# State update of a chunkwise mLSTM layer: one 128x258 fp32 matmul for each pair of heads instead of two column-tiled 128x129 ones, with the chunk loop of TensorE rolled up

## The diff under test

TensorE now multiplies the pair's 128 columns of weighted keys (both heads) by the pair's 258 columns of v in one matmul, which writes 128 partitions x 258 columns: the two diagonal blocks are the heads' sums, the two others are not used. VectorE updates each head's block by itself, on 64 partitions, with two operations instead of one, so the counter `state_done` goes up by 64 instead of 32 in each half; every `update_state` now has the wait for the outputs. The loop over chunks in TensorE's program is written as two hardware loops (chunks 1 to 3 and 5 to 7) with chunks 0 and 4 outside; before, all eight were in the program text.

```diff
--- before.py
+++ after.py
@@ -1263,12 +1263,13 @@
 
                 def update_state(c, g):
 
-                    if g % 2 == 0:
-                        dve.wait_ge(n_done, h * 16 + c * 2 + g // 2 + 1)
+                    dve.wait_ge(n_done, h * 16 + c * 2 + g // 2 + 1)
                     dve.wait_ge(upd_done, h * 32 + c * 4 + g + 1)
-                    nc.vector.scalar_tensor_tensor(out=state[:, g, :], in0=state[:, g, :], scalar=dec[:, g:g + 1],
-                                                   in1=ps[:, 3 - g % 2, 0:VW],
-                                                   op0=ALU.mult, op1=ALU.add).then_inc(state_done, 1)
+                    for a in range(2):
+                        r = slice(64 * a, 64 * a + 64)
+                        nc.vector.scalar_tensor_tensor(out=state[r, g, :], in0=state[r, g, :], scalar=dec[r, g:g + 1],
+                                                       in1=ps[r, 3 - g % 2, VW * a:VW * a + VW],
+                                                       op0=ALU.mult, op1=ALU.add).then_inc(state_done, 1)
 
                 def head_scale_a(c):
 
@@ -1726,7 +1727,7 @@
 
                     now = bass.ds(c * P, P)
 
-                    pe.wait_ge(state_done, past(h * 32 + c * 4))
+                    pe.wait_ge(state_done, past(h * 64 + c * 8))
                     for g in range(4):
 
                         pair = pick[:, :, :].rearrange("p h c -> p (h c)")[:, 2 * g * P + DQK:2 * g * P + DQK + P]
@@ -1765,12 +1766,10 @@
                         pe.wait_ge(dec_done, h * 8 + c + 1)
                     else:
 
-                        pe.wait_ge(state_done, past(h * 32 + c * 4 + (g - 1)))
-
-                    for a in range(2):
-                        last = pe.matmul(ps[64 * a:64 * a + 64, 3 - g % 2, 0:VW], kw[:, 2 * g + a, :],
-                                         v1[:, c, 2 * g + a, :], start=True, stop=True, skip_group_check=True)
-                    last.then_inc(upd_done, 1)
+                        pe.wait_ge(state_done, past(h * 64 + c * 8 + 2 * (g - 1)))
+
+                    pe.matmul(ps[:, 3 - g % 2, 0:2 * VW], kw[:, 2 * g:2 * g + 2, :], v1[:, c, 2 * g:2 * g + 2, :],
+                              start=True, stop=True).then_inc(upd_done, 1)
 
                 def outputs(c, q):
 
@@ -1822,7 +1821,7 @@
                     if v_before:
                         turn_v(c * 2 + (V_BLOCKS - 1), 1)
                     beside(c, 0, 0, 3, v_before, v_beside)
-                    if c in (0, TILES // 2):
+                    if isinstance(c, int):
 
                         pe.wait_ge(v_kept, past(h * 16 + c * 2 + V_BLOCKS))
                     state_sum(c, 0)
@@ -1848,8 +1847,12 @@
                 pe.wait_ge(colt_kept, h + 1)
                 pe.wait_ge(const_pool, CONST_SET)
                 pe.wait_ge(const_dve, 2)
-                for c in range(TILES):
-                    chunk(c, c == 0, c <= TILES // 2, c < TILES // 2)
+                chunk(0, True, True, True)
+                with pe.Fori(1, TILES // 2) as c:
+                    chunk(c, False, True, True)
+                chunk(TILES // 2, False, True, False)
+                with pe.Fori(TILES // 2 + 1, TILES) as c:
+                    chunk(c, False, False, False)
 
                 def o_unit(j, s, is_first):
                     pe.wait_ge(split_lo, past(h * SP_ + j * 2 + (OB + s + 1)))
@@ -1894,7 +1897,7 @@
                     turn_rows(xn2[i % 2], 4 + 2 * (i % 2), turned2)
 
 
-                pe.wait_ge(state_done, past(h * 32 + 32))
+                pe.wait_ge(state_done, past(h * 64 + 64))
                 pe.wait_ge(ht_kept, past(h * 8 + 8))
                 pe.wait_ge(wolo_done, h * 4 + 2)
                 for i in range(TILES):
```

## What the kernel has to compute

```python
def mlstm_mixer(u, w_in, b_if, norm_g, w_out):
    q, k, v, o_pre, if_pre = jnp.split(u @ w_in, [nq, 2 * nq, 2 * nq + nv, 2 * nq + 2 * nv], axis=-1)
    ...
    def step(carry, inp):                     # one chunk of positions
        c_st, n_st, m_st = carry
        qc, kc, vc, li, lf = inp
        ...
        scores = jnp.einsum('bhtd,bhsd->bhts', qc, kc) * jnp.exp(log_d - m_t[..., None])
        num = w_inter[..., None] * jnp.einsum('bhtd,bhde->bhte', qc, c_st) + jnp.einsum('bhts,bhse->bhte', scores, vc)
        den = w_inter * jnp.einsum('bhtd,bhd->bht', qc, n_st) + jnp.sum(scores, axis=-1)
        h = num / jnp.maximum(jnp.abs(den), jnp.exp(-m_t))[..., None]
        ...
        w_k = jnp.exp(log_w - m_new[..., None])[..., None] * kc
        c_st = decay[..., None, None] * c_st + jnp.einsum('bhsd,bhse->bhde', w_k, vc)
        n_st = decay[..., None] * n_st + jnp.sum(w_k, axis=2)
        return (c_st, n_st, m_new), h
    ...
    return (h * jax.nn.sigmoid(o_pre)) @ w_out
```

## The kernel as it stood

| what | value |
|---|---|
| median of 3 runs | 2254.42 us (2253.76 to 2257.32) |
| the profiled execution | 2257.32 us, span 2255.7 us |
| mean granted TensorE clock | 0.988 of full speed |
| TensorE matmul busy | 2180.0 us, 97% of the span |
| TensorE weight load busy | 1801.1 us, 80% |
| VectorE busy | 1315.4 us, 58% |
| ScalarE busy | 896.3 us, 40% |
| GpSimd busy | 221.1 us, 10% |
| chain that ended last, by engine | TensorE 89%, VectorE 4%, ScalarE 2%, issue 2% |

### One profiled run, no edit

One profiled execution on the slowest core, in us unless ns is written; L12 is line 12 of the kernel. 1 busy time (PEld: TensorE's weight loads), 2 busy tenths in 40 slices (PEclk: granted clock), 3 DMA queues, 4 the chain that ended last, 5 costly groups with the idle time before them and its releaser, 6 DMA issues.

```text
span 2255.7 us, 29520 instructions
## 1 busy us (share of the span) xinstructions
PE 2180.0 (97%) x10504; PEld 1801.1 (80%) x10520; DVE 1315.4 (58%) x1990; ACT 896.3 (40%) x1552; POOL 221.1 (10%) x291
## 2 busy tenths in 40 slices
PE   7999999969999999999999999999699999999997
PEld 6888888858888888788888888888588888887886
DVE  6325665366757565578651366644775656566764
ACT  5223455244333333345432344543433333333442
POOL 2000110041101010100010001000510101010000
PEclk9999999989999999999999999999899999999999
DMA  4112125113232324763421211331233232356442
GB/s 141 56 56 57 47 66 178 75 56 112 99 112 98 111 93 146 276 226 113 146 75 38 74 49 56 120 142 57 64 112 111 93 111 98 105 189 232 149 132 89
DMA packets 215329, 245.79 MB, mean 109 GB/s; under 512 B 12096, under 2 KB 159552, under 8 KB 215232
## 3 DMA queue, kind: packets, MB, share of 16 engines
q1 hardware_dynamic: 193792, 170.55, 24.8%
q0 software_dynamic: 21440, 73.94, 8.6%
HBM read 187.31 MB, written 57.15 MB: 108 GB/s over the span
## 4 chain that ended last, share of the span: by engine, by line
PE 89%; DVE 4%; ACT 2%; issue 2%; DMA 1%; POOL 1%; SPq 0%; DVEq 0%; POOLq 0%; ACTq 0%
PE ps L1938 12%; PE ps L1941 12%; PE ps L1940 12%; PE ps L1625 8%; PE ps L1627 8%; PE ps L1626 8%; PE ps L1978 6%; PE ps L1980 6%; PE ps L1982 6%; PE ps L1612 2%; PE ps L1610 2%; PE ps L1611 2%; PE ps L1794 2%; DMA g_in<-ops_hbm 1%; PE ps L1789 1%
## 5 line engine op out<-in xcount | busy, mean ns | idle before, releaser
L1413 DVE TENSOR_TENSOR ring<-raw_f,ring 128x512 fp32r<-128x512 f32 x308 | 215.7, 701 | 188.3 <-ACT ring L912 187.0
L1625 PE MATMUL ps<-u_lo,wp_hi 128*128 128x512 f32 x768 | 307.2, 400 | 1.4 <-DVE wp_lo L1096 1.1
L1627 PE MATMUL ps<-u_hi,wp_lo 128*128 128x512 f32 x768 | 300.6, 391 | 0.0
L1626 PE MATMUL ps<-u_hi,wp_hi 128*128 128x512 f32 x768 | 300.0, 391 | 0.0
L912 ACT CAST ring<-raw_f 128x512 fp32r<-128x512 f32 x308 | 191.1, 622 | 259.1 <-PE ps L1941 194.1
L1938 PE MATMUL ps<-u_lo,ring 128*128 128x512 f32 x704 | 276.3, 392 | 4.3 <-DVE ring L1413 3.4
L1940 PE MATMUL ps<-u_hi,ring 128*128 128x512 f32 x704 | 275.3, 391 | 0.0
L1941 PE MATMUL ps<-u_hi,ring 128*128 128x512 f32 x704 | 275.1, 391 | 0.0
L1978 PE MATMUL ps<-ring,ring 128*128 128x512 f32 x616 | 242.1, 393 | 5.8 <-DVE ring L1513 5.8
L1980 PE MATMUL ps<-ring,ring 128*128 128x512 f32 x616 | 240.9, 391 | 0.0
L1982 PE MATMUL ps<-ring,ring 128*128 128x512 f32 x616 | 240.9, 391 | 0.0
(11 more groups left out here) (199 smaller groups left out, 3534.9 us busy)
## 6 DMA issues: line engine op xcount, KB each, us to landing
ops_hbm<-kept POOLq DMA_DIRECT2D x154, 256.0 KB, 2.4
g_in<-ops_hbm SPq DMA_DIRECT2D x154, 256.0 KB, 2.7
raw<-in_ml_w_in_dram SPq DMA_DIRECT2D x22, 1024.0 KB, 5.3
raw_f<-in_ffn_w_gate_dram SPq DMA_DIRECT2D x44, 512.0 KB, 4.7
raw_f<-in_ffn_w_up_dram SPq DMA_DIRECT2D x44, 512.0 KB, 4.6
b<-in_ffn_w_down_dram SPq DMA_DIRECT2D x88, 256.0 KB, 5.0
raw<-in_ml_w_in_dram SPq DMA_DIRECT2D x32, 512.0 KB, 3.8
x_in<-in_x_dram SPq DMA_DIRECT2D x16, 512.0 KB, 6.3
```

Source lines behind the costliest of these rows:

```text
L1413: nc.vector.tensor_tensor(four(ring[slot][:, 1, :]), feed_source(q, s), four(ring[slot][:, 0, :].bitcast(F32)), ALU.subtract).then_inc(w_l ...
L1625: pe.matmul(banks(bank), wh, u_lo[:, t, k, :], start=(k == 0), stop=False, skip_group_check=True)
L1626: pe.matmul(banks(bank), wh, u_hi[:, t, k, :], start=False, stop=False, skip_group_check=True)
L1627: last = pe.matmul(banks(bank), wl, u_hi[:, t, k, :], start=False, stop=(k == KD - 1), skip_group_check=True)
```

## Measured

Slower: a run takes 0.56% more time than it did.

| | before | after |
|---|---|---|
| median of 5 runs | 2254.42 us (2253.32 to 2257.32) | 2267.9 us (2264.32 to 2269.48) |
| profiled execution | 2257.32 us, span 2255.7 us | 2268.67 us, span 2267.5 us |
| TensorE matmul busy | 2180.0 us | 2189.3 us |
| VectorE busy | 1315.4 us | 1333.6 us |

The ratio is 1.0056 with a 95% interval of 1.0045 to 1.0067: by this ratio the change costs 12.6 us, between 10.1 and 15.1.

The account below looks back on a forecast made before the run. The prediction took TensorE to bound the kernel in the chunks: 10.6 us more for the state sums of 64 pairs plus 1 us for the loops, with VectorE's extra work absorbed, gave 2266 us, between 2253 and 2278 us.

Parts of the forecast that it names:

- TensorE as the bound: In a 23.00 us stretch inside the chunks TensorE is busy throughout, so time added there reaches the end almost whole.
- Size of a record: In the state sums, a full-width float32 record of 258 columns takes 0.23 us at two passes, 0.46 us a pair.
- old price: State sums before the change: eight half-width records for two pairs, from 197.20 to 197.79 us, 0.295 us for a pair.
- 10.6 us predicted: State sums on TensorE: 0.165 us more for each of 64 pairs (two halves, eight chunks, four pairs).
- VectorE: State updates: a second operation per pair, about 0.3 us each, absorbed by idle times of 1.33 and 0.99 us a chunk.
- The loops: Twelve looped chunks on TensorE: register arithmetic for addresses and waits adds 1 us in all; no matmul is removed.
- The other side: State sums: 0.124 us is the full-width weight load's price; a pair takes 0.25 us, kernel near 2251.5 us; chance of faster 0.12.

## Looking back

### Why the prediction was right, and where its steps were off

- **The main cause is the number of columns that TensorE streams for the state sums.** The prediction took a float32 matmul (two records in the profile) as paid by its columns, so that one full-width matmul of 258 columns costs more than two half-width ones of 129 that run side by side. Measured: two pairs of heads hold TensorE for 0.96 us instead of 0.59 us, and each of the 16 chunks is on average 0.57 us longer (20.76 to 21.32 us for one of them), 9.1 us of the 12.6 us. With the second 129 columns left out and all else of the change kept, two pairs took 0.54 us, the chunk 20.46 us, and the kernel 2255.72 us, the time of before (ratio 0.9995, interval 0.9986 to 1.0005) and 12.2 us less than the changed kernel.
- **TensorE as the bound.** It is busy for 23.00 of 23.00 us in the chunks both before and after, and 0.28 us more in each of the two places of a chunk made it 0.56 us longer. That step held.
- **Size of a record.** Predicted 0.23 us for 258 columns, from two passes at the pace of the 512-column F32R matmuls. Measured: the four records of two pairs start 0.22 us apart, and the second 129 columns cost 0.105 us a record. This fits the Trainium skill, page "FP8 and Floating Point Precision", section Matmul Precision, which says that true FP32 takes four passes through the array: two records with two passes each. The 0.124 us that the prediction set beside it for 129 columns is a mean over records that mostly start 0.11 us apart, one of them 0.21 us. For two pairs the term was some 0.05 us too large.
- **A cost that was missed.** Behind the last of the four records the outputs start only 0.31 us after it, 0.09 us more than the step between records; with 129 columns it was 0.20 us against 0.11 us. The half-width matmuls paid about the same at their end, 0.20 us against 0.10 us for two records side by side. The prediction's old price, 0.59 us for two pairs, holds this cost, and its new one, 0.92 us, does not. So 0.96 us was measured: 0.04 us more than predicted, 1.3 us over the 32 places where two pairs are summed.
- **A gain that was missed.** The prediction also looked only at the time from the first state sum to the outputs. In the kernel before, the first half-width matmul starts 0.32 us after the projection matmul ahead of it; the full-width one starts 0.23 us after it, as any projection matmul does. So 0.09 us come back in each of 32 places, 2.9 us. 10.6 us predicted, less 2.9, plus 1.3, make 9.0; the chunks show 9.1. The Trainium skill, page "TensorEngine Tiling (Array Packing)", section Tiling Modes (Key Properties), says that a change of the tiling mode drains the engine; the later start agrees with it, and the weight load bears it out: before, its record begins at 197.19 us, with the matmul, and after at 196.69 us, 0.22 us ahead of it. Weight loads in the timeline (before, then after):

```profile
197.19 0.42 PEld L1771 LDWEIGHTS ps<-v,kw 128*64 128x64 f32 x8 [0.35 <-issue]
```

```profile
196.69 0.85 PEld L1771 LDWEIGHTS ps<-v,kw 128*128 128x128 f32 x4
```

- **VectorE.** The prediction had its extra operations absorbed by idle time. It held: with the split update alone the kernel took 2255.88 us beside 2255.85 us, and the chunk stayed at 20.77 us. One operation on 64 partitions cost 0.37 us (1.49 us for four), more than the 0.3 us assumed.
- **The loops.** 1 us was added for register arithmetic in the chunks. The step failed: with and without the loops a chunk is 21.32 us. The total differs by 1.0 us (2267.84 and 2266.81 us), but the two ranges overlap and the difference lies outside the chunks; that it is the size of the predicted term is chance.
- **The other side.** The prediction's rival, that the 0.124 us from one full-width 129-column record to the next is the price of a weight load and not of the columns, would have made two pairs 0.50 us; they took 0.96 us with 258 columns and 0.54 us with 129.
- **What the sum did not hold.** The predicted 2266 us was near the measured 2267.9 us in part by luck: the sum adds 11.6 us, all of it in the chunks; the chunks give 9.1 us, and some 2 to 4 us lie outside them, for which the sum has no term. In the first pair of traces they are two longer waits at the start of the down projection (2.20 and 2.25 us before, 3.52 and 3.56 us after) with a slower clock behind the second. Those waits end with a load from memory (14.33 us before, 15.44 us after for the first) and vary much: 4.17 and 0.80 us with the wide matmul and the chunks written out. Why the runs with the wide matmul are 11.0 to 13.5 us slower by their medians, and not 9.1, stays open. The loops may have a part in it: the second wait was 3.01 to 3.66 us in three traces with rolled loops and 0.80 to 2.75 us in five without, and with 129 columns the written-out form was 3.5 us faster than the rolled one by the medians, timed apart from it and with overlapping intervals.

### What to carry to other kernels

Where TensorE is full, count what a matmul streams: joining two half-width matmuls into one halves the instructions, but when half of the product is thrown away, the streamed columns decide. Read the price of a group from the start of the matmul ahead of it to the start of the one behind it, since a change of the matmul's form costs time at either end of a group (0.09 to 0.10 us here). VectorE, with idle time in the same chunk, took a doubled number of state updates here at no cost that the runs show.

### What the runs showed of the hardware

Splitting an operation of VectorE by partitions saves nothing: one of 64x129 took 0.35 us in the median, one of 128x129 0.347 us. TensorE lost 0.09 to 0.10 us where its matmuls went from full to half width, and again where the state sums went over to the outputs, which read 64 partitions. Rolling the chunks into loops with addresses in registers left the chunk at 21.32 us, to a hundredth. The loads behind the two waits at the down projection took 12.8 to 16.0 us in the eight traces, while the same kind of load takes 2.7 us in the median over the kernel.
